# Scaled x ahead of the second norm, a split end with six stores, and conditions turned first, in a two-layer decoder step

## What was changed

Three parts. (1) During the output projection of layer 0 VectorE already multiplies each finished pair of x tiles by its scale (into HF), with the samples' shift taken relative to the prompt's; the squares of the last two pairs go to TensorE unsummed; the root comes before the reciprocal; HH is made by ScalarE with the shift as its bias; and the first adaLN sum of the convolution module stands right behind the sum of squares. The state rows land in another place, so that HF is free. (2) At the end the last two pairs of squares go to TensorE unsummed as well, the turns into rows stand one step earlier, and rows are scaled and stored in six pieces. (3) In the front the conditions are loaded and turned first, and the first adaLN sum stands around the turns of x; one weight split moves from VectorE to GpSimd.

```diff
-        STROW = [A(HOFF, D, 120), A(HOFF + D, D, 120)]
+        STROW = [GLU[0:120, :, HALO + P * t:HALO + P * t + P] for t in range(2)]
...
-        def ada_sum(pe, x, a, bank):
+        def ada_sum(pe, x, a, bank, between=None):
...
+                if between is not None:
+                    between(c)
...
         def start_act(act):
-            act.dma_start(XROW[0], xp_v[0:P]).then_inc(s_rows[0], 16)
             act.wait_ge(s_cz, 1)
             act.dma_start(CROW[0:1, :], c_prompt).then_inc(s_crow, 16)
             act.dma_start(CROW[1:NC9, :], c_sample).then_inc(s_crow, 16)
+            act.dma_start(XROW[0], xp_v[0:P]).then_inc(s_rows[0], 16)
             act.dma_start(XROW[1], xp_v[P:2 * P]).then_inc(s_rows[1], 16)
...
         def start_pe(pe):
             pe.wait_ge(s_ident, 3)
-            for t in range(3):
-                pe.wait_ge(s_rows[t], 16)
-            for k in range(4):
-                x_turn(pe, k)
             pe.wait_ge(s_silu, 1)
             for k in range(KC):
                 last = pe.transpose(PS[:, M3, k * 32:(k + 1) * 32], CROW[:, k * P:(k + 1) * P], IDENT[0:32, 0:32])
             last.then_inc(s_setup_pe, 1)
+            pe.wait_ge(s_setup_cp, 1)
+
+            def between(c):
+                if c == 2:
+                    for t in range(3):
+                        pe.wait_ge(s_rows[t], 16)
+                    for k in range(4):
+                        x_turn(pe, k)
+
+            ada_sum(pe, 0, 0, M0, between)
+            for k in range(4, 8):
+                x_turn(pe, k)
             pe.wait_ge(s_vec, 8 * 16)
             pe.transpose(PS[:, M2, 0:112], VROWS1, IDENT[0:112, 0:112])
             pe.transpose(PS[:, M2, 112:208], VROWS2, IDENT[0:96, 0:96]).then_inc(s_setup_pe, 1)
-            pe.wait_ge(s_setup_cp, 1)
-            ada_sum(pe, 0, 0, M0)
-            for k in range(4, KC):
+            for k in range(8, KC):
...
         def start_dve(dve):
-            for k in range(4):
-                x_copy(dve, k)
+            dve.memset(CROW, 0.0).then_inc(s_cz, 1)
             dve.wait_ge(s_setup_pe, 1)
             dve.tensor_copy(CT[:], PS[:, M3, :].rearrange("p (k c) -> p k c", c=32)).then_inc(s_setup_cp, 1)
+            for k in range(8):
+                x_copy(dve, k)
             dve.wait_ge(s_setup_pe, 2)
             dve.tensor_copy(VT[:], PS[:, M2, 0:208]).then_inc(s_setup_cp, 1)
             dve.wait_ge(x_sq, 3)
             link(dve, "dve", dve.tensor_scalar(RT[:, 0:3], RT[:, 0:3], 1.0 / D, EPS, ALU.mult, ALU.add))
             dve.reciprocal(RT[:, 0:3], RT[:, 0:3]).then_inc(s_stat, 1)
-            for k in range(4, KC):
+            for k in range(8, KC):
...
-            lo(dve, 0)
...
+            lo(pool, 0)
...
-                if q == 14:
-                    scale_times_gain(dve, 1)
                 if q >= 11:
                     pair_add(dve, q - 11)
+                if q == 12:
+                    dve.wait_ge(ada_done, 20)
+                    scale_times_gain(dve, 1)
+                    sh = ADA[:, 0:16, 1:NC9]
+                    link(dve, "dve", dve.tensor_tensor(sh, sh, bc(ADA[:, 0:16, 0:1], [P, 16, NS]), ALU.subtract))
+                    for x in range(3):
+                        pair_scaled(dve, x)
+                if q > 12:
+                    pair_scaled(dve, q - 10)
+            pair_add(dve, 5)
+            pair_scaled(dve, 6)
             add_gated(dve, 144, 1, 14, 15)
-            for x in range(5, 8):
-                pair_add(dve, x)
+            xt = XT[:, 14:16, :]
+            dve.tensor_tensor(SQ2[7 % 3], xt, xt, ALU.mult).then_inc(n1_last, 1)
+            pair_scaled(dve, 7)
+
+        def pair_scaled(dve, x):
+
+            for k in (2 * x, 2 * x + 1):
+                dve.tensor_scalar(HF[:, k, 0:SEQ], XT[:, k, 0:SEQ], ADA[:, 16 + k, 0:1], None, ALU.mult)
+            dve.tensor_tensor(part(HF[:, 2 * x:2 * x + 2, SR0:R]), part(XT[:, 2 * x:2 * x + 2, SR0:R]),
+                              bc(ADA[:, 16 + 2 * x:18 + 2 * x, 1:NC9].unsqueeze(3), [P, 2, NS, DS]), ALU.mult).then_inc(n1_mod, 1)
...
-                pool.dma_start(STROW[t], state_conv[0, 4 * t:4 * t + 4].rearrange("s w d -> (s w) d")).then_inc(st_ld, 16)
+                pool.dma_start(STROW[t], state_conv[0, 4 * t:4 * t + 4].rearrange("s w (k c) -> (s w) k c", c=P)).then_inc(st_ld, 16)
...
         def norm1_pe(pe):
-            pe.wait_ge(n1_add, 8)
+            pe.wait_ge(n1_add, 6)
             pe.wait_ge(st_cp, 8)
             for x in range(2):
-                last = pe.matmul(PS[:, M3, 0:R], ONES[:], S2[:, x, :], start=x == 0, stop=x == 1)
+                pe.matmul(PS[:, M3, 0:R], ONES[:], S2[:, x, :], start=x == 0, stop=False)
+            pe.wait_ge(n1_sq, 7)
+            for x in range(2):
+                pe.matmul(PS[:, M3, 0:R], ONES[:], SQ2[6 % 3][:, x, :], start=False, stop=False)
+            pe.wait_ge(n1_last, 1)
+            for x in range(2):
+                last = pe.matmul(PS[:, M3, 0:R], ONES[:], SQ2[7 % 3][:, x, :], start=False, stop=x == 1)
             last.then_inc(n1_sum, 1)
+            ada_sum(pe, X_AB, A_AB, M0)
 
         def norm1_act(act):
             pair_square(act, 6)
-            pair_square(act, 7)
-            act.activation(RT[:, 3:4], RT[:, 3:4], ACT.Sqrt)
+            act.activation(RT[:, 2:3], RT[:, 3:4], ACT.Sqrt)
             hi(act, 4 * P_AB + 3)
-            root(act, 3)
+            act.wait_ge(n1_sum, 1)
+            act.activation(RB, PS[:, M3, 0:R], ACT.Sqrt, bias=RT[:, 3:4], scale=1.0 / D).then_inc(s_root, 1)
             act.wait_ge(w_used, 4 * P_AB)
             for k in range(KC):
-                if k % 2 == 0:
-                    act.wait_ge(s_hf, 4 + k // 4 + 1)
-                    link(act, "act", act.activation(HF[:, k, 0:SEQ], HF[:, k, 0:SEQ], ACT.Identity,
-                                                    bias=ADA[:, k, 0:1], scale=ADA[:, 16 + k, 0:1]))
-                else:
-                    act.wait_ge(n1_mod, k // 2 + 1)
-                act.activation(HH[:, k, :], HF[:, k, :], ACT.Copy).then_inc(s_hh, 1)
+                act.wait_ge(s_hf, 4 + (k + 1 if k < 4 else k // 4 + 4))
+                act.activation(HH[:, k, :], HF[:, k, :], ACT.Identity, bias=ADA[:, k, 0:1]).then_inc(s_hh, 1)
 
         def norm1_dve(dve):
-            dve.wait_ge(n1_sum, 1)
-            link(dve, "dve", dve.tensor_scalar(RB, PS[:, M3, 0:R], 1.0 / D, EPS, ALU.mult, ALU.add))
-            dve.reciprocal(RB, RB).then_inc(s_stat, 1)
-            dve.wait_ge(st_tr, 8)
+            rb = PS[:, M2, 0:R]
             dve.wait_ge(s_root, 3)
-            for q in range(5):
-                if q < 4:
-                    ks = slice(4 * q, 4 * q + 4)
-                    hs = part(HF[:, ks, SR0:R])
-                    link(dve, "dve", dve.tensor_tensor(HF[:, ks, SR0:R], XT[:, ks, SR0:R],
-                                                       bc(RB[:, SR0:R].unsqueeze(1), [P, 4, NS * DS]), ALU.mult))
-                    link(dve, "dve", dve.tensor_tensor(hs, hs, bc(ADA[:, 16 + 4 * q:20 + 4 * q, 1:NC9].unsqueeze(3), [P, 4, NS, DS]), ALU.mult))
-                    link(dve, "dve", dve.tensor_tensor(hs, hs, bc(ADA[:, 4 * q:4 * q + 4, 1:NC9].unsqueeze(3), [P, 4, NS, DS]), ALU.add))
-                    dve.tensor_tensor(HF[:, ks, 0:SEQ], XT[:, ks, 0:SEQ], bc(RB[:, 0:SEQ].unsqueeze(1), [P, 4, SEQ]),
-                                      ALU.mult).then_inc(s_hf, 1)
-                    dve.wait_ge(s_hf, 4 + q + 1)
-                    for k in (4 * q + 1, 4 * q + 3):
-                        dve.tensor_scalar(HF[:, k, 0:SEQ], HF[:, k, 0:SEQ], ADA[:, 16 + k, 0:1], ADA[:, k, 0:1],
-                                          ALU.mult, ALU.add).then_inc(n1_mod, 1)
-                if q:
-                    for k in range(4 * q - 4, 4 * q):
-                        lo_part(dve, HF, k, k, 2 * KC + k)
+            dve.reciprocal(rb, RB).then_inc(s_stat, 1)
+            dve.wait_ge(s_stat, 3)
+
+            def samples(q):
+                hs = HF[:, 4 * q:4 * q + 4, SR0:R]
+                link(dve, "dve", dve.tensor_tensor(hs, hs, bc(rb[:, SR0:R].unsqueeze(1), [P, 4, NS * DS]), ALU.mult))
+                return dve.tensor_tensor(part(hs), part(hs), bc(ADA[:, 4 * q:4 * q + 4, 1:NC9].unsqueeze(3), [P, 4, NS, DS]), ALU.add)
+
+            def prompt(k, n):
+                hp = HF[:, k:k + n, 0:SEQ]
+                dve.tensor_tensor(hp, hp, bc(rb[:, 0:SEQ].unsqueeze(1), [P, n, SEQ]), ALU.mult).then_inc(s_hf, 1)
+
+            def low(k):
+                dve.wait_ge(s_hh, 2 * KC + k + 1)
+                dve.scalar_tensor_tensor(HL[:, k, :], HF[:, k, :], ADA[:, k, 0:1], HH[:, k, :].bitcast(F32),
+                                         ALU.add, ALU.subtract).then_inc(s_hl, 1)
+
+            samples(0)
+            for k in range(4):
+                prompt(k, 1)
+                if k:
+                    low(k - 1)
+            low(3)
+            for q in range(1, 4):
+                samples(q)
```

(129 more changed lines are left out.)

## The computation

```python
def rmsnorm(x, g):
    r = rsqrt(mean(x * x, axis=-1) + EPS)
    return x * r * g

def adaln_mod(c, w, b):                 # three parts of 2048: shift, scale, gate
    return split(silu(c) @ w + b, 3)

for layer in (0, 1):
    h = rmsnorm(x, norm_g[layer]) * (1.0 + scale) + shift
    if layer == 0:                      # gMLP heads and block-sparse attention over a paged cache
        y = mixer_ab(h @ ab_w_in) @ ab_w_out
    else:                               # Conformer convolution over 31 rows
        a, b, z = split(h @ c_w_in, 3)
        y = (silu(layernorm(conv(a * sigmoid(b)) + conv_b)) * silu(z)) @ c_w_out
    x = x + gate * y
y_prompt, y_sample = rmsnorm(x, final_norm_g)
```

## The kernel as it stood

| what | value |
|---|---|
| median of 3 runs | 1252.81 us (1251.19 to 1253.66) |
| profiled execution, its own time | 1251.29 us |
| its span | 1249.6 us |
| PE busy | 1177.8 us, 94% |
| PE weight loads busy | 1042.2 us, 83% |
| DVE busy | 715.1 us, 57% |
| ACT busy | 561.2 us, 45% |
| POOL busy | 329.9 us, 26% |
| HBM | 260 GB/s over the span |

### Profiler output for the unedited kernel

The page is one execution under the profiler, slowest core; times in us unless marked ns, Lnnn a source line. Parts: engine busy times, 40 slices in busy tenths (PEclk is TensorE's granted clock), DMA queues, the critical chain, the costliest instruction groups (busy, mean ns, idle before and its releaser), DMA issues.

```text
span 1249.6 us, 23664 instructions
## 1 busy us (share of the span) xinstructions
PE 1177.8 (94%) x9320; PEld 1042.2 (83%) x9320; DVE 715.1 (57%) x1360; ACT 561.2 (45%) x707; POOL 329.9 (26%) x206
## 2 busy tenths in 40 slices
PE   4899999999999999999999996899999999999995
PEld 2689888878888877887789886799999889999994
DVE  1755645545544656434354346479999996682122
ACT  3333424333444445323233235566666655574442
POOL 1000000000010013000000003367766779506771
PEclk9999999999999999999999998899999999999998
DMA  9999899999898878999999995274848445454432
GB/s 298 331 321 351 288 327 315 375 359 350 297 312 276 309 246 268 310 364 325 347 368 337 301 329 172 68 272 153 294 153 276 135 153 182 138 170 165 156 119 92
DMA packets 236274, 324.87 MB, mean 260 GB/s; under 512 B 12365, under 2 KB 152461, under 8 KB 235245
## 3 DMA queue, kind: packets, MB, share of 16 engines
q1 hardware_dynamic: 233040, 312.78, 73.9%
q0 software_dynamic: 1936, 7.78, 2.1%
q10 hardware_dynamic: 1188, 2.79, 0.7%
HBM read 317.96 MB, written 7.06 MB: 260 GB/s over the span
## 4 chain that ended last, share of the span: by engine, by line
PE 70%; DVE 20%; issue 3%; ACT 2%; DMA 2%; SPq 1%; POOL 0%; ACTq 0%; DVEq 0%; POOLq 0%
PE PS L306 17%; PE PS L310 16%; PE PS L309 16%; DVE PS L1687 13%; PE PS L392 6%; PE PS L975 4%; PE PS L1002 3%; PE PS L1233 2%; SPq L379 1%; DVE WLO L300 1%; DMA WRAW<-in_ab_w_out 1%; DMA ACTS<-in_x_sample 1%; PE PS L500 1%; DVE PS L1681 1%; PE PS L405 1%
## 5 line engine op out<-in xcount | busy, mean ns | idle before, releaser
L306 PE MATMUL PS<-HH,WHI 128*128 128x288 f32 x2176 | 664.5, 305 | 30.0 <-DVE HL L449 14.6
L310 PE MATMUL PS<-HH,WLO 128*128 128x288 f32 x2176 | 644.7, 296 | 0.0
L309 PE MATMUL PS<-HL,WHI 128*128 128x288 f32 x2176 | 644.5, 296 | 0.0
L306 PEld LDWEIGHTS PS<-HH,WHI 128*128 128x128 f32 x2176 | 412.1, 189 | 53.0 <-issue 36.7
L295 ACT ACTIVATE WHI<-WRAW 128x1024 fp32r<-128x1024 f32 x272 | 283.9, 1057 | 372.7 <-PE PS L310 296.2
L309 PEld LDWEIGHTS PS<-HL,WHI 128*128 128x128 f32 x2176 | 412.3, 189 | 0.0
L310 PEld LDWEIGHTS PS<-HH,WLO 128*128 128x128 f32 x2176 | 411.5, 189 | 0.0
L300 POOL TENSOR_TENSOR WLO<-WRAW,WHI 128x1024 fp32r<-128x1024 f32 x116 | 279.4, 2430 | 234.8 <-ACT WHI L295 234.8
L300 DVE TENSOR_TENSOR WLO<-WRAW,WHI 128x1024 fp32r<-128x1024 f32 x156 | 192.1, 1234 | 173.2 <-ACT WHI L295 172.7
L1687 DVE SCALAR_TENSOR_TENSOR PS<-ACTS,CWT,PS 128x288 f32<-128x288 f32 x448 | 192.4, 515 | 0.0
L1663 ACT ACTIVATE ACTS<-ACTS 128x1088 f32<-128x1088 f32 x32 | 70.4, 2201 | 60.5 <-DVE ACTS L1685 34.8
(11 more groups left out here) (266 smaller groups left out, 740.8 us busy)
## 6 DMA issues: line engine op xcount, KB each, us to landing
XR<-in_ada_w SPq DMA_DIRECT2D x192, 512.0 KB, 8.7
WRAW<-in_ab_w_in SPq DMA_DIRECT2D x112, 512.0 KB, 7.7
WRAW<-in_c_w_in SPq DMA_DIRECT2D x96, 512.0 KB, 3.6
XR<-in_cache_b_k SPq DMA_DIRECT2D x128, 256.0 KB, 5.2
XR<-in_cache_b_v SPq DMA_DIRECT2D x128, 256.0 KB, 5.9
WRAW<-in_ab_w_out SPq DMA_DIRECT2D x32, 512.0 KB, 10.0
WRAW<-in_c_w_out SPq DMA_DIRECT2D x32, 512.0 KB, 3.3
ACTS<-in_x_prompt ACTq DMA_DIRECT2D x2, 1024.0 KB, 8.2
```

Source lines behind the costliest of these rows:

```text
L306: first = pe.matmul(out, whi, HH[:, k, :], start=start, stop=False)
L309: pe.matmul(out, whi, HL[:, k, :], start=False, stop=False)
L310: return pe.matmul(out, wlo, HH[:, k, :], start=False, stop=stop)
```

## Expected

The prediction took TensorE's waits for chains of other engines at three places as the bound. Gains of 12 (second norm), 2.5 (front) and 7 (end), less 1, made 20.5 us: from 1252.8 to 1232 us, range 1225 to 1239.

## On the chip

Run time went down by 1.0%.

| | before | after |
|---|---|---|
| median | 1253.24 us (4 runs, 1251.19 to 1254.50) | 1239.41 us (4 runs, 1239.15 to 1243.38) |
| ratio to before | | 0.9897, 95% interval 0.9877 to 0.9917 |
| profiled execution, its own time | 1251.29 us | 1239.15 us |
| its span | 1249.6 us | 1237.4 us |

The account below looks back on a forecast made before the run.

Parts of the forecast that it names:

- the 12 that were forecast: Second norm: 5.8 us from a shorter chain, 3.6 from a moved adaLN sum, about 2.5 from full clock; 12 in all.
- The norm's chain saves 5.8 us: Second norm, last output product to convolution module's first product: wait of 15.8 us falls to about 10, 5.8 saved.
- The forecast chain: Second norm: 0.8 square, 0.7 two matmuls, 0.5 root, 2.0 reciprocal, 4.5 first four tiles; counted as about 10 us.
- The adaLN sum of 3.6 us moves into the wait: Second norm: the sum for a later adaLN part, 3.57 us at 800.54, moves into TensorE's wait; 3.6 us saved.
- Full clock gives 2.5 us more in the first product behind the norm: TensorE kept at work, so 25 matmuls run at a pitch of 0.14 us instead of 0.24; about 2.5 us saved.
- VectorE's added work costs 1 us together with the state rows: Output stage: some 8 us more work on half idle VectorE, and state rows in 512-byte pieces on busy DMA; 1 us lost.
- The danger named beside it: Output stage: added VectorE work and small pieces delay weight splits, TensorE loses 25 us, 1257 us; chance of slower 0.02.
- The front gives 2.5 us: Front: conditions first bring the first adaLN sum earlier; the second waits for 4 MB, so 2.5 of some 5 us kept.
- The end gives 7 us: End: 11.0 us from last product to first scaling of rows become 4 to 5, stores start earlier; 7 us saved.

## Review

### Why the prediction was right in its direction and too high in its gain

**The main cause of the measured outcome.** The median went from 1253.24 to 1239.41 us. The end of the kernel gives some 7 us, the second norm 4.4 us in place of the 12 that were forecast, and the front little that can be measured. The second norm gave so little because the scaling of x, moved onto VectorE during the output projection, ran into GpSimd's weight splits: a pair of scalings takes 0.61 us alone and 2.7 us beside a split. Three such slow pairs during and behind the last product put the last gated sum (VectorE adds the last output product to x) 5.1 us behind that product's last matmul, where 0.33 us is usual. With GpSimd's four splits left out, all else kept, the sum followed in 0.33 us, and the stretch from the output projection (its 12th gated sum) to an adaLN reduction at 900 us fell from 154.0 to 149.1 us, by the whole 4.9 us that had been lost. The time's ratio to the kernel before went from 0.9897 to 0.9869, with intervals that overlap, so it is the traces that show this cause.

**The norm's chain saves 5.8 us: right, apart from what precedes it.** From the last gated sum to the first product were 15.8 us before and 10.4 us after, 5.4 saved; the three other traces with the old norm have 16.7. The forecast chain was "about 10 us", but its listed terms add up to 8.5: 2.0 to the reciprocal and 6.5 from there to the first product. Measured were 3.9 and 6.5. The list had left out the gated sum itself, 1.3 us, and the rounding up to 10 made good for it by luck.

**The adaLN sum of 3.6 us moves into the wait: right.** It ran there while VectorE made the factors, and nothing waited for it, though it took 5.25 us: TensorE had waited twice before it, 2.2 and 2.5 us, and the mean granted clock was 0.83 of full in the 10 us from 775.

**Full clock gives 2.5 us more in the first product behind the norm: wrong, 0.2 us.** The matmuls did run at full pace, but that pace bought nothing. VectorE makes four low parts (the part of the input that HL holds) every 4.07 us and TensorE uses them up in about 3.2, so the product waited three times, 0.65 us by the trace with nearly 1 us from one matmul to the next. From its first matmul to the start of TensorE's next work were 15.5 us, and 15.6 before, where its first 25 matmuls ran at the reduced clock. The slow matmuls of before had hidden VectorE's pace. So behind the last gated sum the norm gained 5.4 + 3.6 + 0.2 = 9.2 us of the 9.3 measured, not 12.

**VectorE's added work costs 1 us together with the state rows, since VectorE is half idle there: this is the step that failed.** The work was counted by its own durations and by an average of idle time. It cost 4.9 us, for a scaling that starts beside a GpSimd split ends only when the split has ended. The trace of before could have warned: there an addition of squares by VectorE took 2.86 us beside a split and 0.75 us alone. Holding the splits back until the last scaling was done freed the scalings (all 16 between 345 and 354 ns) but not the kernel: the splits then ran beside the low parts, one of which took 2.26 us in place of 0.51, the first product came 3.9 us later behind the last gated sum, and the ratio stayed at 0.9902. The Trainium skill says of such a pair that the second to issue "fully blocks" until the first finishes (SBUF — State Buffer, Summary: rules for kernel authors). The trace agrees: the three slow pairs of scalings ended 0.15, 0.41 and 0.41 us behind the split that ran beside them. The state rows, laid down in pieces of 512 bytes, cost about 1.2 us of their own in the traces: 18.4 us instead of 17.2 between the 8th and the 9th gated sum with this edit alone, 18.4 to 19.9 in the five traces with pieces against 17.2 to 17.5 in the three without. In the median of ten runs it could not be told from nothing (ratio 1.0007, 0.9994 to 1.0020). The danger named beside it, that weight splits come late throughout the output projection and cost 25 us, did not come: up to its 12th gated sum the changed kernel was still 1.3 us ahead.

**The front gives 2.5 us: not settled, and too high as a mean.** The one pair of traces showed 2.8 us, as if to confirm it, which was luck of the execution. Alone in the kernel before, the front's ratio was 1.0005 (0.9983 to 1.0026), with ten runs from 1250.5 to 1260.6 us; taken out of the changed kernel it raised the ratio from 0.9897 to 0.9916, with intervals that overlap. The new order starts TensorE on the adaLN sum earlier and then lets it wait for weights in between, and the same eight matmuls took 1.06 us in the trace of the changed kernel and 1.93 us in that of the front alone. The first record of the full granted clock (2.4 GHz, 1.2 ahead of it by the matmuls' pace) stands at 18.0, 27.8, 28.1 and 44.6 us in the four traces with the new order, and the second adaLN part follows it: reduced at 38.4, 41.4, 41.5 and 47.7 us. With the old order the record stands between 22.5 and 26.3 us. The prediction had no term for this. What decides when the clock rises was not tried.

**The end gives 7 us: right within the interval.** Alone it gave 7.0 us (5.0 to 9.2). In the pair of traces it is 7.7 us behind the last gated sum, of which 6.9 lie before the first scaling of rows (4.2 us in place of 11.0), less 1.3 us in the last output products, into which the turns moved and for which the forecast had no term: 6.4 us.

Summed as the two traces have it, with 1.3 us for all that precedes the 12th gated sum: 1.3 + 4.4 + 7.7 - 1.3 = 12.1 us, the 12.2 us between the two spans.

### What to carry to other kernels

Before work is moved onto a half idle VectorE, look at what GpSimd does in the same microseconds, and search the trace at hand for a VectorE instruction that is long beside GpSimd's and short elsewhere. Price each SBUF-to-SBUF instruction there at the length of GpSimd's, not at its own, and prefer operands in PSUM. Moving GpSimd's work a few microseconds moves the block with it, so see that it falls beside instructions that read PSUM. And where a gain is read from one pair of traces in a stretch that varies from run to run, such as the first 50 us here, take more executions before it is counted.

### What the runs showed of the hardware

- VectorE `tensor_scalar` of 128x256 in SBUF: 0.35 us alone, up to 2.52 us beside a GpSimd `tensor_tensor` of 2.4 us; GpSimd's own rose to 2.92 us. `scalar_tensor_tensor` with two SBUF inputs: 0.51 us alone, up to 2.26 us beside it; `tensor_tensor` of 128x576 in SBUF: 0.76 us alone, 2.86 us beside it. A `tensor_tensor` of 128x256 with one input in PSUM stayed at 0.41 us throughout.
- The same eight adaLN matmuls at 20 us took 1.06, 1.93, 1.94 and 1.94 us in four executions with the same front (the first record of the full granted clock at 18.0, 44.6, 28.1 and 27.8 us), and the second adaLN part was reduced up to 9.3 us apart.
- Loads of 240 rows of 8 KB into SBUF: 240 packets of 8192 bytes at 0.56 us each as whole rows, 480 packets of 4096 bytes at 0.33 us each when every row is laid down in 16 pieces.
- From the first to the last gated sum of the eight output products of layer 1 were 91.9 us in every trace with six turns between them and 93.2 us in every trace with nine, to 0.1 us, while the first of these sums lay up to 14 us apart.
